# Modulation vectors 2, 3 and 4 of the first layer: products on GpSimd and sums on ScalarE in place of VectorE's running sums

## The chip, the cores and the metric

The kernel runs on one core of one Trainium2 chip. The metric is the device time of one execution in microseconds (us); lower is better. The core has a matrix engine (TensorE, PE in the rows), a vector engine (VectorE, DVE), a scalar engine (ScalarE, ACT), a general engine (GpSimd, POOL) and a queue engine for transfers (SyncE, SP). Each engine runs its own instruction list strictly in order; the lists are tied together by semaphores.

## What is computed

Two transformer blocks of two layers each run one after the other over 256 tokens of width 1024; in the first block a second set of 256 context tokens runs along through the first layer. Everything is modulated by a conditioning vector: six vectors per layer (shift, scale and gate of the mixer, shift, scale and gate of the feed-forward part) come from one matrix product of the vector with `w_mod`, and in the first layer this is done twice, for `c` and for `c_ctx`.

```python
def adaln(cvec, w, b, n):
    m = jax.nn.silu(cvec) @ w[:, : n * D_MODEL] + b[: n * D_MODEL]
    return jnp.split(m, n, axis=-1)

# first block, first layer, for the tokens and, with cmod, for the context
hl = modulate(rms_norm(x_lat, norm1_g[l]), sh1, sc1)
...
x_lat = x_lat + g1 * mixer_merge(pa, o, pc, P, lam_init)
h2 = modulate(rms_norm(x_lat, norm2_g[l]), sh2, sc2)
x_lat = x_lat + g2 * conv_ffn(h2, P)
```

The change concerns `g1` (vector 2), `sh2` (vector 3) and `sc2` (vector 4) of the first layer, for both conditioning vectors. The first is wanted by the residual after the mixer's output product, the other two by the second normalisation of the layer.

## The kernel before

Activations lie transposed in SBUF: 128 channels on the partitions, tokens along the row, eight such tiles (`KT`) for the width of 1024. Weights come in blocks of 128x1024 or a little less through a ring of four buffers that SyncE fills. Each block is split into a rounded high part (ScalarE, `split`, L1053) and a low rest (VectorE, `split`, L1389, written back into the ring), and a product of weights is three matmuls per tile (L817 to L819). ScalarE's split may start when TensorE has finished the product three splits earlier.

`stage_order` writes one list of stages by hand, and every engine walks this list and issues its own part of each stage (`walk`). `Weave.product` puts the two halves of a weight product into the list and, after each half, one beat: the next step of all tasks that hang behind a product, run beside it (the 31 taps of the convolution, the attention pipeline) or run steadily. The steady task is `mod_stages`. So what an engine does between two halves of a product is fixed, and an engine that waits holds up all that stands later in its list.

A modulation vector is not made with a matmul here (vector 0 of the first layer excepted). For each tile `k` of a vector, a row `n` of `MODS`, a block `w` of 128x1024 transposed weights is loaded by a GpSimd queue into one of two buffers (`modring`, `load` in `gpsimd_program`), and VectorE multiplies it with the conditioning vector spread over all partitions (`rows[0]`, `rows[1]`) and sums along the row in the same instruction (`mod` in `vector_program`, L1413, with `mod_scratch` as the unused output). In the first layer each row is done for two vectors. When the eighth tile is done, the bias is added (L1421). GpSimd's `mod` waits for VectorE (`mod_taken`) and issues the load two rows on. Rows 0 to 7 are done at the very start, rows 8 to 31 are vectors 2, 3 and 4 of the first layer, rows 32 to 39 its vector 5, then come the other layers. `mod_stages` places one row behind every second half of a product: row 8 behind the first half of the first product.

GpSimd also spreads the key scales (`qk_root`, L1888), multiplies with the cosines of the rotary embedding (`qk_rot`, L1895) and makes the low part of the feed-forward activations (`hid_split`, L1901). VectorE works through the taps (L1509), the rotary sums (L1563 from PSUM, L1567 within SBUF) and the splits.

```python
    def mod(n):                                     # gpsimd_program
        if n >= EARLY_MODS and n + 2 < len(MODS):
            q.wait_ge(*at("mod_taken", n))
            load(n + 2)
```

Of the kernel before, what the change touches and what calls it, by code (L numbers as in the profile page):

```python
# [13 lines left out]
ACT = mybir.ActivationFunctionType  # L14
# [4 lines left out]
KT = D // P  # L19
# [182 lines left out]
MODS = mod_plan()  # L202
EARLY_MODS = KT
LAST_CTX_MOD = max(m for m, mod in enumerate(MODS) if 1 in mod[3])
MODS_OF = [[m for m, mod in enumerate(MODS) if mod[0] == layer] for layer in range(4)]
# [255 lines left out]
def mod_stages():  # L461


    first = list(range(EARLY_MODS, MODS_OF[0][-1] + 1))
    second = list(range(MODS_OF[0][-1] + 1, LAST_CTX_MOD + 1))
    third = list(range(LAST_CTX_MOD + 1, MODS_OF[2][-1] + 1))
    yield from one_each([("mod", m) for m in first + second], 1)
    yield [("row_load",)]
    yield from ([], [], [], [("row",)])
    for n in range(0, len(third), 2):  # L470
        yield [("mod", third[n])]
        yield [("mod", m) for m in third[n + 1:n + 2]]
        yield []
    yield from one_each([("mod", m) for m in MODS_OF[3]], 2)
# [566 lines left out]
def scalar_program(nc, prog, m, order):  # L1041
# [27 lines left out]
    def product(gi, part):  # L1069
        for t in SPLITS_AT[gi] if part == 0 else ():  # L1070
            split(t)

    def root(layer, which, event):
        n = 2 * T if layer == 0 or (layer, which) == (1, 1) else T
        act(m.dots[:, 7:8], eps, ACT.Sqrt)
        q.wait_ge(*at(*event))
        act(m.roots["x"][:, 0:n // P], m.banks.of("norm", layer, which)[:, 0:n // P], ACT.Sqrt, bias=eps, scale=1.0 / D).then_inc(
            *made.inc("drained", "norm", layer, which))
# [279 lines left out]
    def branch_out(layer, c, i):  # L1358
# [3 lines left out]

    stages = dict(start=start, product=product, norm=norm, final=final, lam=lam, row=row, conv_gate=conv_gate, qk_raw=qk_raw,
                  qk_root=qk_root, v_out=v_out, u_out=u_out, vg_out=vg_out, vg_norm=vg_norm, gmlp=gmlp,
# [8 lines left out]
def vector_program(nc, prog, m, order):  # L1373
# [32 lines left out]
    def mod(n):  # L1406
        layer, which, k, vectors = MODS[n]
        w = m.early[KT + n] if n < EARLY_MODS else m.modring[n % 2]
        q.wait_ge(*at("mod_landed", n))
        for vec in vectors:  # L1410
            q.wait_ge(*at("row", vec))
            own()
            i = stt(m.mod_scratch[:], w[:, 0:D], 1.0, m.rows[min(vec, 1)][:], ALU.mult, ALU.mult,  # L1413
                    accum_out=m.mod(layer, which, k, vec % 2))
            i.then_inc(*made.inc(*(["mod_taken", n] if vec == vectors[-1] else [])))
        if k == KT - 1:
            own()
            base = layer * NT2 + which * KT
            for vec in vectors:
                g = m.mods[:, base:base + KT, vec % 2]  # L1420
                i = tt(g, g, m.c("b_mod", KT, base), ALU.add)  # L1421
            i.then_inc(*made.inc("mods", layer, which))

    def norm(layer, which):
# [399 lines left out]
    def branch_out(layer, c, i):  # L1824
# [9 lines left out]
        for b in (1, 2):  # L1834
# [5 lines left out]

    stages = dict(start=start, product=product, mod=mod, norm=norm, final=final, lam=lam, conv_in=conv_in, tap=tap,
                  conv_centre=conv_centre, conv_root=conv_root, conv_norm=conv_norm, qk_root=qk_root, qk_norm=qk_norm,
# [9 lines left out]
def gpsimd_program(nc, prog, m, a, order):  # L1852
# [19 lines left out]
    def mod(n):  # L1872
        if n >= EARLY_MODS and n + 2 < len(MODS):
            q.wait_ge(*at("mod_taken", n))
            load(n + 2)

    def row_load():
# [33 lines left out]
    def forget_rows(layer, hd):  # L1911
        q.wait_ge(*at("drained", "forget_rows", layer, hd))
        for c0, n, base in ((0, P, 0), (P, T, P)):
# [4 lines left out]

    stages = dict(start=start, mod=mod, row_load=row_load, qk_root=qk_root, qk_rot=qk_rot, hid_split=hid_split, tile_raw=tile_raw,
                  forget_rows=forget_rows)  # L1920
# [205 lines left out]
```

## Time and profile before

| | us |
|---|---|
| median of 3 runs | 2289.73 |
| lowest, highest | 2285.88, 2290.07 |
| the profiled execution | 2293.07 |
| its span, first to last instruction | 2291.8 |
| TensorE busy | 2023.2 |
| VectorE busy | 1524.9 |
| ScalarE busy | 901.2 |
| GpSimd busy | 276.4 |

The profile is of one execution. Busy shares over the whole span mix stages with different limits, so the rows below are mostly of the stretch from 92 to 361 us, in which rows 8 to 31 of the modulation are made: the first input products and the convolution's gate (92 to 118 us), keys and queries (118 to 188), values and attention (188 to 299), and the end of the mixer (299 to 361), up to the output product.

### The profile page before, as it was taken

Reading aid. Unit: us, or ns where it says so; the run is one execution under the profiler, and the core shown is the slowest. Engines: PE = TensorE matmul, PEld = TensorE weight load, DVE = VectorE, ACT = ScalarE, POOL = GpSimd, SP = SyncE. Lnnn points to the kernel's source line nnn. Section 1 sums busy time; section 2 is a strip of 40 time slices with the busy share of each in tenths; the row PEclk is TensorE's granted clock in tenths of the full one; section 3 lists DMA queues with packets and bytes.
Section 4 is the critical chain, followed back from the end, with each engine's and each line's share of the span. In section 5 each row is a group of like instructions: output and inputs, shape, how many; then the busy total and the mean of one; then the engine's idle time right before and its main releaser. Section 6 shows DMA issues by size and latency. Waiting matters only on the chain.

```text
span 2291.8 us, 30749 instructions
## 1 busy us (share of the span) xinstructions
PE 2023.2 (88%) x12376; PEld 1758.0 (77%) x12376; DVE 1524.9 (67%) x2742; ACT 901.2 (39%) x1513; POOL 276.4 (12%) x343
## 2 busy tenths in 40 slices
PE   4887658799999979768999998999999998899998
PEld 4775537587788668568999886768999886768998
DVE  3697768976687678788866475546456476546445
ACT  2323432332133143434454444524444444524443
POOL 0020000122122102011210110001210110000220
PEclk9999868899999979879999999999999999999999
DMA  8232113346765734155654332234554342234543
GB/s 321 70 133 93 63 52 134 129 176 217 261 234 206 259 141 157 64 205 203 244 182 176 134 138 74 84 127 161 184 186 175 134 147 83 71 122 159 187 167 133
DMA packets 70494, 354.29 MB, mean 155 GB/s; under 512 B 7504, under 2 KB 11984, under 8 KB 48080
## 3 DMA queue, kind: packets, MB, share of 16 engines
q1 hardware_dynamic: 43712, 255.32, 30.8%
q0 software_dynamic: 26640, 97.01, 11.8%
q8 instruction: 98, 1.61, 0.3%
q14 instruction: 44, 0.36, 0.0%
HBM read 351.24 MB, written 1.05 MB: 154 GB/s over the span
## 4 chain that ended last, share of the span: by engine, by line
PE 57%; DVE 28%; ACT 6%; DMA 5%; issue 3%; SPq 1%; POOL 0%; DVEq 0%; ACTq 0%
PE psum L817 15%; PE psum L819 15%; PE psum L818 15%; DVE sb_mod_scratch L1413 6%; DVE r_ring L1389 5%; DMA sb_modring<-w_modT 4%; PE psum L860 3%; ACT sb_hi L1053 3%; PE psum L844 3%; DVE sb_tmp L1509 2%; PE psum L766 1%; DVE sb_tmp L1454 1%; ACT sb_tmp L1328 1%; PE psum L875 1%; DVE sb_cols L1608 1%
## 5 line engine op out<-in xcount | busy, mean ns | idle before, releaser
L817 PE MATMUL psum<-r_h_hi,sb_hi 128*128 128x256 f32 (+1 forms) x2608 | 833.3, 320 | 51.8 <-DVE r_h_lo L1446 24.8
L1389 DVE TENSOR_TENSOR r_ring<-sb_ring,sb_hi 128x1024 fp32r<-128x1024 f32 (+3 forms) x490 | 558.2, 1141 | 436.3 <-ACT sb_hi L1053 435.5
L819 PE MATMUL psum<-r_h_hi,r_ring 128*128 128x256 f32 (+1 forms) x2608 | 808.3, 310 | 0.0
L818 PE MATMUL psum<-r_h_lo,sb_hi 128*128 128x256 f32 (+1 forms) x2480 | 765.3, 309 | 0.0
L1053 ACT ACTIVATE sb_hi<-sb_ring 128x1024 fp32r<-128x1024 f32 (+3 forms) x490 | 477.6, 976 | 612.2 <-PE psum L819 554.6
L817 PEld LDWEIGHTS psum<-r_h_hi,sb_hi 128*128 128x128 f32 x2608 | 502.1, 193 | 124.8 <-issue 61.6
L819 PEld LDWEIGHTS psum<-r_h_hi,r_ring 128*128 128x128 f32 x2608 | 503.4, 193 | 26.0
L818 PEld LDWEIGHTS psum<-r_h_lo,sb_hi 128*128 128x128 f32 x2480 | 480.0, 194 | 21.8
L1413 DVE SCALAR_TENSOR_TENSOR sb_mod_scratch<-sb_modring,sb_crow 128x1024 f32<-128x1024 f32 x224 | 287.3, 1283 | 70.8 <-DMA sb_modring<-w_modT 56.6
L817 PE MATMUL psum<-r_arena,sb_hi 128*128 128x256 f32 (+1 forms) x704 | 221.1, 314 | 10.7 <-DVE r_ring L1389 10.5
L819 PE MATMUL psum<-r_arena,r_ring 128*128 128x256 f32 (+1 forms) x704 | 219.1, 311 | 0.0
L818 PE MATMUL psum<-r_arena,sb_hi 128*128 128x256 f32 (+1 forms) x704 | 219.1, 311 | 0.0
L1901 POOL TENSOR_TENSOR r_arena<-sb_tmp,r_arena 128x256 fp32r<-128x256 f32 (+1 forms) x88 | 122.9, 1396 | 688.3 <-ACT r_arena L1268 688.0
L1866 POOL DMA_DIRECT2D sb_modring<-w_modT x176 | 96.7, 549 | 894.8 <-DVE sb_mod_scratch L1413 769.3
L817 PEld LDWEIGHTS psum<-r_arena,sb_hi 128*128 128x128 f32 x704 | 133.4, 189 | 24.4 <-DVE r_ring L1389 16.9
L819 PEld LDWEIGHTS psum<-r_arena,r_ring 128*128 128x128 f32 x704 | 133.5, 190 | 8.3
L818 PEld LDWEIGHTS psum<-r_arena,sb_hi 128*128 128x128 f32 x704 | 133.6, 190 | 7.7
L860 PE MATMUL psum<-sb_mix,sb_ring 128*128 128x256 f32 (+1 forms) x288 | 84.7, 439 | 5.1 <-DVE sb_tmp L1832 5.1
L860 PEld LDWEIGHTS psum<-sb_mix,sb_ring 128*128 128x128 f32 (+1 forms) x288 | 54.6, 208 | 34.6 <-issue 19.9
L1261 ACT ACTIVATE sb_tmp<-sb_tmp 128x512 f32<-128x512 f32 (+1 forms) x44 | 23.1, 525 | 141.0 <-DVE sb_tmp L1680 141.0
L1509 DVE SCALAR_TENSOR_TENSOR sb_tmp<-sb_arena,sb_params,sb_tmp 128x512 f32<-128x512 f32 (+1 forms) x120 | 76.3, 678 | 0.0
L844 PE MATMUL psum<-sb_hi,r_h_hi 128*128 128x512 f32 (+4 forms) x208 | 57.6, 380 | 20.2 <-ACT sb_arena L1149 9.5
(246 smaller groups left out, 2079.8 us busy)
## 6 DMA issues: line engine op xcount, KB each, us to landing
sb_ring<-w_stream SPq DMA_DIRECT2D x174, 1024.0 KB, 4.8
sb_modring<-w_modT POOLq DMA_DIRECT2D x176, 512.0 KB, 4.1
sb_ring<-w_stream SPq DMA_DIRECT2D x64, 704.0 KB, 4.0
sb_arena<-w_mod SPq DMA_DIRECT2D x8, 512.0 KB, 13.0
sb_ring<-w_stream SPq DMA_DIRECT2D x4, 912.0 KB, 4.5
sb_ring<-w_stream SPq DMA_DIRECT2D x6, 512.0 KB, 3.6
sb_ring<-w_stream SPq DMA_DIRECT2D x4, 768.0 KB, 4.1
sb_ring<-w_stream SPq DMA_DIRECT2D x4, 640.0 KB, 3.8
```

Source lines behind the costliest of these rows:

```text
L817: mm(m.now[:, 0:n], hi[:, k, :], z_hi, start=begin, stop=False)
L818: mm(m.now[:, 0:n], hi[:, k, :], z_lo, start=False, stop=False)
L819: i = mm(m.now[:, 0:n], lo[:, k, :], z_hi, start=False, stop=end)
L844: i = mm(m.token_banks[tt][:, 0:ncol], z[:, tt * P:(tt + 1) * P], w[:, k, 0:ncol], start=begin, stop=end)
L860: i = mm(bank[:, 0:T], w[r0:r1, k, part * P:(part + 1) * P], m.mix[r0:r1, k, 0:T], start=n == 0, stop=n == 2)
L1053: act(m.high(grp), m.weights(grp)[0], ACT.Copy).then_inc(*highs.inc("hi", t))
L1261: act(t, t, ACT.Silu).then_inc(*made.inc("act", layer, j))
L1389: tt(rounded, plain, m.high(grp).bitcast(F32), ALU.subtract).then_inc(*lows.inc("lo", t))
L1413: i = stt(m.mod_scratch[:], w[:, 0:D], 1.0, m.rows[min(vec, 1)][:], ALU.mult, ALU.mult, accum_out=m.mod(layer, which, k, vec % 2))
L1509: stt(y, a, m.p1("conv_w", 1, i * TAPS + d), y, ALU.mult, ALU.add).then_inc(*made.inc("tap", layer, d, i))
L1866: nc.gpsimd.dma_start(m.modring[n % 2][:], src).then_inc(*landed[n % 2].dma("mod_landed", n))
L1901: tt(lo, t, hi.bitcast(F32), ALU.subtract).then_inc(*made.inc("hid_low", layer, j))
```

## The change

The 24 rows 8 to 31 leave VectorE. GpSimd multiplies the block with the first vector into `mod_scratch` and with the second in place; ScalarE copies each product onto itself with a running sum into the modulation column. In the list, row `n` gets its products where it was, and its sums (`mod_sum`) one row later, in front of the next row's products; the load two rows on is issued behind the sums. VectorE adds the bias in the stage of the eighth sum, and waits for it there. One more beat is spent behind row 31, so that rows 32 and up stand one beat later.

```diff
+GPSIMD_MODS = [m for m, mod in enumerate(MODS) if mod[0] == 0 and mod[1] in (2, 3, 4)]
...
 def mod_stages():
-    first = list(range(EARLY_MODS, MODS_OF[0][-1] + 1))
+    first = list(range(GPSIMD_MODS[-1] + 1, MODS_OF[0][-1] + 1))
...
+    for n, m in enumerate(GPSIMD_MODS):
+        yield [("mod_sum", m - 1)] * (n > 0) + [("mod", m)]
+        yield []
+    yield [("mod_sum", GPSIMD_MODS[-1])]
     yield from one_each([("mod", m) for m in first + second], 1)
...
+    def mod_sum(n):
+
+        layer, which, k, vectors = MODS[n]
+        for vec in vectors:
+            p = m.modring[n % 2] if vec else m.mod_scratch
+            q.wait_ge(*at("mod_product", n, vec))
+            act(p[:], p[:], ACT.Copy, accum_out=m.mod(layer, which, k, vec)).then_inc(*made.inc("mod_sum", n, vec))
+        prog.events[("mod_taken", n)] = prog.events[("mod_sum", n, 1)]
...
     def mod(n):
         layer, which, k, vectors = MODS[n]
+        if n in GPSIMD_MODS:
+            return
...
+    def mod_sum(n):
+        if MODS[n][2] == KT - 1:
+            q.wait_ge(*at("mod_sum", n, 1))
+        add_bias(n)
...
     def mod(n):
-        if n >= EARLY_MODS and n + 2 < len(MODS):
+        if n in GPSIMD_MODS:
+            w = m.modring[n % 2]
+            q.wait_ge(*at("mod_landed", n))
+            q.wait_ge(*at("row", 1))
+            q.wait_ge(*at(*(("mod_sum", n - 1, 0) if n > GPSIMD_MODS[0] else ("mod_taken", n - 1))))
+            tt(m.mod_scratch[:], w[:], m.rows[0][:], ALU.mult).then_inc(*made.inc("mod_product", n, 0))
+            q.wait_ge(*made.now())
+            tt(w[:], w[:], m.rows[1][:], ALU.mult).then_inc(*made.inc("mod_product", n, 1))
+        elif n >= EARLY_MODS and n + 2 < len(MODS):
             q.wait_ge(*at("mod_taken", n))
             load(n + 2)
+
+    def mod_sum(n):
+        q.wait_ge(*at("mod_taken", n))
+        load(n + 2)
```

## Rows read from the trace of the kernel before

**Rows 1.** The page, part 1: span, and busy time of each engine.

```profile
span 2291.8 us, 30749 instructions
PE 2023.2 (88%) x12376; PEld 1758.0 (77%) x12376; DVE 1524.9 (67%) x2742; ACT 901.2 (39%) x1513; POOL 276.4 (12%) x343
```

**Rows 2.** The chain of work, 91 to 361 us, shares by line.

```profile
by line: DVE sb_mod_scratch L1413 16.5%; DVE sb_tmp L1509 11.8%; DVE sb_cols L1608 5.1%; PE psum L844 4.9%; PE psum L817 4.7%; PE psum L818 4.6%; PE psum L819 4.5%; PE psum L965 4.2%; DVE r_ring L1389 3.9%; DVE sb_tmp L1623 3.7%; PE psum L7
```

**Rows 3.** Busy time by stretch: length; PE, PEld, DVE, ACT, POOL; PE clock; DMA.

```profile
92.00:118.00 26.00, 26.00 (x115) 20.99 (x114) 23.33 (x35) 7.17 (x10) 2.64 (x5) 1.00 0.47 162
118.00:188.00 70.00, 63.96 (x307) 51.53 (x307) 66.78 (x107) 21.34 (x36) 13.91 (x19) 0.95 0.36 128
188.00:299.00 111.00, 73.74 (x332) 52.07 (x330) 80.80 (x173) 46.12 (x97) 4.89 (x9) 0.85 0.20 72
299.00:361.00 62.00, 32.74 (x160) 27.52 (x160) 38.12 (x90) 20.04 (x35) 3.49 (x7) 0.66 0.17 59
```

**Rows 4.** GpSimd's timeline, load issues behind rows 8, 13, 21 and 28.

```profile
94.37 0.53 POOL L1866 DMA_DIRECT2D sb_modring<-w_modT  x1 [87.72 <-DVE sb_mod_scratch L1413]
...
118.25 0.53 POOL L1866 DMA_DIRECT2D sb_modring<-w_modT  x1 [5.35 <-DVE sb_mod_scratch L1413]
...
188.03 0.60 POOL L1866 DMA_DIRECT2D sb_modring<-w_modT  x1 [8.19 <-DVE sb_mod_scratch L1413]
...
298.73 0.54 POOL L1866 DMA_DIRECT2D sb_modring<-w_modT  x1 [10.67 <-DVE sb_mod_scratch L1413]
```

**Rows 5.** VectorE's waits, 92 to 361 us: total, times, longest.

```profile
DVE sb_mix L1627 <- PE psum L965: 23.8, 6, 9.0
DVE r_ring L1389 <- ACT sb_hi L1053: 17.5, 9, 2.6
```

**Rows 6.** VectorE by line, 118 to 188 us: busy, mean ns, idle before.

```profile
L1509 DVE SCALAR_TENSOR_TENSOR sb_tmp<-sb_arena,sb_params,sb_tmp 128x512 f32<-128x512 f32 x33 | 27.6, 874 | 0.0
L1413 DVE SCALAR_TENSOR_TENSOR sb_mod_scratch<-sb_modring,sb_crow 128x1024 f32<-128x1024 f32 x16 | 19.6, 1225 | 1.2
L1389 DVE TENSOR_TENSOR r_ring<-sb_ring,sb_hi 128x1024 fp32r<-128x1024 f32 x8 | 9.7, 1216 | 1.0 <-ACT sb_hi L1053 1.0
L1567 DVE TENSOR_TENSOR sb_arena<-sb_arena,sb_tmp 128x256 f32<-128x256 f32 x7 | 4.1, 580 | 0.7
L1563 DVE TENSOR_TENSOR sb_arena<-psum,sb_const 128x256 f32<-128x256 f32 x7 | 2.9, 416 | 0.0
...
L1413 DVE DVE_READ_ACCUMULATOR sb_mod_scratch<-sb_modring,sb_crow 128x1 f32 x16 | 1.3, 82 | 0.0
```

**Rows 7.** GpSimd: two lone products on its timeline, two groups of 0 to 362.

```profile
494.93 1.28 POOL L1901 TENSOR_TENSOR r_arena<-sb_tmp,r_arena 128x512 fp32r<-128x512 f32 x1 [2.14 <-ACT r_arena L1268]
...
1180.39 0.74 POOL L1901 TENSOR_TENSOR r_arena<-sb_tmp,r_arena 128x256 fp32r<-128x256 f32 x1 [1.78 <-ACT r_arena L1268]
...
L1895 POOL TENSOR_TENSOR sb_tmp<-sb_tmp,sb_const 128x256 f32<-128x256 f32 x7 | 5.2, 737 | 1.8 <-DVE sb_tmp L1555 1.6
L1888 POOL COPY sb_k_wide<-sb_root_k 128x512 f32<-128x512 f32 x4 | 4.1, 1022 | 9.6 <-DVE sb_root_k L1549 9.6
```

**Rows 8.** Timelines of GpSimd and VectorE around 703 and 1178 us.

```profile
702.92 1.30 POOL L1901 TENSOR_TENSOR r_arena<-sb_tmp,r_arena 128x512 fp32r<-128x512 f32 x1
702.57 2.75 DVE L1389 TENSOR_TENSOR r_ring<-sb_ring,sb_hi 128x1024 fp32r<-128x1024 f32 x1 [0.50 <-ACT sb_hi L1053]
...
1177.54 1.06 POOL L1901 TENSOR_TENSOR r_arena<-sb_tmp,r_arena 128x256 fp32r<-128x256 f32 x1 [3.42 <-ACT r_arena L1268]
1177.95 0.48 DVE L1678 SCALAR_TENSOR_TENSOR sb_tmp<-psum,sb_params,sb_tmp 128x255 f32<-128x255 f32 x1
```

**Rows 9.** ScalarE's timeline: two splits of weights, and one accumulator read.

```profile
100.87 1.06 ACT L1053 ACTIVATE sb_hi<-sb_ring 128x1024 fp32r<-128x1024 f32 x1 [4.50 <-PE psum L819]
...
106.55 1.06 ACT L1053 ACTIVATE sb_hi<-sb_ring 128x1024 fp32r<-128x1024 f32 x1 [4.13 <-PE psum L819]
...
185.83 0.19 ACT L1209 ACTIVATION_READ_ACCUMULATOR sb_tmp<-psum,sb_cols,sb_q_scale 128x1 f32 x1
```

More of the change, by code:

```diff
@@ L1361, in branch_out @@
         act(m.h_hi_r[:, j, 0:T], m.half[3 * (j % 2)], ACT.Copy).then_inc(*made.inc("y_high", layer, j))
-    stages = dict(start=start, product=product, norm=norm, final=final, lam=lam, row=row, conv_gate=conv_gate, qk_raw=qk_raw,
+    stages = dict(start=start, product=product, mod_sum=mod_sum, norm=norm, final=final, lam=lam, row=row, conv_gate=conv_gate, qk_raw=qk_raw,
                   qk_root=qk_root, v_out=v_out, u_out=u_out, vg_out=vg_out, vg_norm=vg_norm, gmlp=gmlp,
@@ L1415, in mod, with add_bias @@
             i.then_inc(*made.inc(*(["mod_taken", n] if vec == vectors[-1] else [])))
+        add_bias(n)
+    def add_bias(n):
+        layer, which, k, vectors = MODS[n]
         if k == KT - 1:
@@ L1422, in mod @@
             i.then_inc(*made.inc("mods", layer, which))
+    def mod_sum(n):
+        if MODS[n][2] == KT - 1:
+            q.wait_ge(*at("mod_sum", n, 1))
+        add_bias(n)
     def norm(layer, which):
@@ L1839, in branch_out @@
             *made.inc("y_low", layer, j))
-    stages = dict(start=start, product=product, mod=mod, norm=norm, final=final, lam=lam, conv_in=conv_in, tap=tap,
+    stages = dict(start=start, product=product, mod=mod, mod_sum=mod_sum, norm=norm, final=final, lam=lam, conv_in=conv_in, tap=tap,
                   conv_centre=conv_centre, conv_root=conv_root, conv_norm=conv_norm, qk_root=qk_root, qk_norm=qk_norm,
@@ L1917, in forget_rows @@
         i.then_inc(*made.inc("cmask", layer, hd))
-    stages = dict(start=start, mod=mod, row_load=row_load, qk_root=qk_root, qk_rot=qk_rot, hid_split=hid_split, tile_raw=tile_raw,
+    stages = dict(start=start, mod=mod, mod_sum=mod_sum, row_load=row_load, qk_root=qk_root, qk_rot=qk_rot, hid_split=hid_split, tile_raw=tile_raw,
                   forget_rows=forget_rows)
```

## The prediction

> **What bounds the kernel now.** I read in this order: the busy shares of the page, the chain of work around the change, the same stretch cut into stages, then single instructions on VectorE and GpSimd. Over the whole span TensorE leads and GpSimd is nearly free (12%) [rows 1]; these shares invite the change, and they are averages over unlike stages. The change touches only modulation rows 8 to 31 (a row is one 128x1024 block of weights, multiplied by two vectors and summed). Row 8 is taken at 94.4 us, row 13 at 118.3, row 21 at 188.0, row 28 at 298.7 [rows 4], row 31 before the last stage below ends. In the chain from 91 to 361 us VectorE's running sums (L1413) are the largest single entry, 16.5%, ahead of the convolution taps (L1509) and ahead of each matmul line [rows 2]. So here VectorE, not TensorE, sets the time, and taking work from it is not idle. By stage [rows 3]: at 92 to 118 us VectorE is busy 23.3 of 26 us, but TensorE has no gap at all; at 118 to 188 VectorE is busy 66.8 of 70 and is the bound; at 188 to 299 (attention) it is busy 80.8 of 111, and waits most for TensorE's attention values and for ScalarE's rounded weights [rows 5]; at 299 to 361 (end of the mixer) it is busy 38.1 of 62 in a chain that passes through all engines.
>
> **What is removed.** One row costs VectorE two passes of 1.225 us with an accumulator read of 0.08 us behind each, and successive instructions overlap a little: some 2.5 us a row on the clock of the timeline, so 24 rows are about 60 us of VectorE. Not all of that is on the path: 5 rows lie in the first stage, 8 in the second, 7 in the third, 3 in the fourth (row 8 is already multiplied long before, because its weights and both vectors are there). The bias adds stay.
>
> **What is added.** On GpSimd two products of 128x1024 a row. No row shows that width. Without a neighbour, 128x256 took 0.74 us and 128x512 took 1.28 us [rows 7]: 0.54 us for each further 256 columns, so 0.74 + 3 x 0.54 = 2.4 us (an estimate), 4.8 us a row, 115 us in all. Bounds: the slope alone gives 2.2, twice the 512 price 2.6. The Trainium skill's GPSIMD Engine Reference (Performance versus the Vector engine) gives 4497 ns for 2048 columns, 2.25 us by halving; with it the sum below would be some 4 us lower. On ScalarE two copies with a running sum a row: 1.06 us for a 128x1024 copy and 0.19 us for reading the accumulator [rows 9], about 1.15 us each when pipelined, 2.3 us a row, 55 us in all. ScalarE is busy 7.2 of 26, 21.3 of 70 and 46.1 of 111 us in the first three stages [rows 3], so the time itself fits; its place matters, below. The issue of the next load (0.53 us, [rows 4]) now stands on GpSimd behind ScalarE's sum, and in front of the next row's products.
>
> **The price that is not in the busy times.** When a GpSimd product of 1.30 us began at 702.92, a VectorE subtraction with both inputs in SBUF, 1.22 on average in the second stage [rows 6], took 2.75: it gave nothing while the product ran. A VectorE instruction with one input in PSUM, during a product at 1177.5, kept its 0.48 us [rows 8]. So two kinds of VectorE work exist: with two SBUF inputs (taps, splits of weights, the rotary add L1567) it excludes GpSimd's products, with PSUM inputs it doesn't. The Trainium skill states the same exclusion as a lock for the whole instruction (SBUF, section Who interferes with whom) and advises to keep what would be blocked off the critical path; the trace agrees (2.75 against 1.22 + 1.30). If the two shared the port instead, stage two below would come out near its old length, but row 702.57 rules that out.
>
> **Stage by stage.** *92 to 118 (rows 9 to 13).* Now each row is a circle: load issue 0.53, product 2.4, a VectorE split that takes its turn 1.14, product 2.4, ScalarE's sum 1.15, some 0.2 of handing over: 7.8 us. TensorE gives a product of weights every 5.7 us (ScalarE's splits wait for it, at 100.87 and 106.55 [rows 9]). ScalarE waits in order, and behind its wait stand the splits for TensorE and the drains of the k heads. It was ahead: a split is needed two products later, 11.4 us less 1.06 and 1.2 for the two parts of the split, 9 us of cover. 4 to 5 rows x 2.1 = 9 us late at the start of the next stage. TensorE is covered, but the k drains, and with them VectorE's next stage, aren't: +9. Bounds 0 (cover holds) and +11.
> *118 to 188 (8 rows).* What excludes each other: 33 taps x 0.69 (0.87 in the row, which holds today's blocking [rows 6]) = 22.8, 8 splits x 1.14 = 9.1, 7 rotary adds x 0.43 = 3.0, together 34.9 us of VectorE; on GpSimd 16 x 2.4 = 38.4, 7 rotary products x 0.74 and 4 copies x 0.76 to 1.02 [rows 7], together 47. Sum 82 against 70: +12 if all else hides. If nothing hides, VectorE's 66.8 less 21 of sums plus 47 is 93: +23. I take +16, as VectorE's instructions with PSUM inputs (the rotary one alone is 2.9 us here [rows 6]) coincide in part, and +2 for the wait that VectorE now makes before the bias add of vector 2: +18.
> *188 to 299 (7 rows, 15.8 us each).* Saved at most 7 x 2.5 = 17, blocked at most 7 x 4.8 = 34: bounds -17 and +17. Of each row's two products the first should fall where VectorE waits for ScalarE's exponentials (up to 2.6 us, [rows 5]), and the second should meet the split behind that wait: about 2.4 lost for 2.5 saved. VectorE's wait before the bias of vector 3 adds some 2, since ScalarE's sums stand behind two exponentials: +2.
> *299 to 361 (rows 29 to 31).* Saved at most 7.5. Against it: the normalisation of the gate, with SBUF inputs throughout, meets the products of row 28 (about 5); and row 31 is multiplied only after ScalarE has summed row 30, and both engines then wait for its sum ahead of the convolution's normalisation. Three circles of 7.8 us fit hardly better than the three rows before. Bounds -7.5 and +7: I take +4.
> *Later.* Rows 32 and up move one step later in the weave (half a weight product); two of them still stand behind the convolution's normalisation, one between the last residual and the second norm. Cost zero, covered by the same neighbours; without that cover one row, 2.5 us.
> Sum: 9 + 18 + 2 + 4 = +33 us. The profiled execution took 2293.07 with a span of 2291.8; it would become 2326. It lies 3.3 above the median of the runs, 2289.73, so I predict 2289.73 + 33 = 2323.
>
> **The rivals.** *Faster.* In attention both products fall under VectorE's waits (23.8 us for TensorE's values and 17.5 us for ScalarE's splits in 92 to 361 [rows 5]), and the first stage's lag is eaten by its cover: 0 + 12 - 17 - 7 = -12, about 2278. It decides if less than 2.5 us is blocked per row in attention; for it speaks VectorE's idle 30 of 111 us there, against it that GpSimd starts when ScalarE allows, not when VectorE rests. *No change.* The blocking takes back just what was freed, and GpSimd's circle is hidden: 2290. *The circle becomes the bound.* GpSimd's products, its old work and ScalarE's sums in one chain set every row, also at 188 to 299, because the in-order waits of four engines add: all upper bounds, 11 + 23 + 17 + 7 = +58, about 2348; for it speaks that every one of 48 products has a wait on another engine. TensorE's granted clock, 0.85 and 0.66 in the last two stages [rows 3], could fall further if it waits more; it is not priced, as TensorE is off the chain there.
>
> **How the numbers follow.** A measurement of this kernel can tell about 0.2%, 4.6 us, from no change. Forecast (2300 to 2338): 0.70. Circle as the bound (2338 to 2360): 0.15. No change: 0.07. Faster: 0.08. Range 2298 to 2346: it leaves out the faster case, most of the unchanged one and the end of the circle. Faster 0.08, same 0.07, slower 0.85.
>
> **What the profile after would show.** GpSimd busy near 276 + 115 = 390 us and more, as waits for the port are in its records; VectorE's line for the sums 48 instructions shorter; taps and splits between 95 and 340 us with durations up to 0.69 + 2.4 and 1.14 + 2.4 us. ScalarE waiting for GpSimd's products ahead of its splits in the first stage. The second norm about 33 later, and everything behind it shifted by that alone. I would be wrong if a 128x1024 product takes under 2 us, if taps keep 0.69 us beside it, or if the stretch 188 to 299 shrinks by over 10 us.

## The result, and the profile after

The changed kernel takes 2322.14 us (median of 4 runs, 2319.26 to 2325.16), the kernel before 2289.9 beside it (2285.88 to 2294.6): a ratio of 1.0146, 95% interval 1.0123 to 1.017, so about 32 us slower. The profiled execution took 2321.81 against 2293.07, 28.7 more, and its span grew by the same 28.7. The second normalisation of the layer comes at 441.3 us in place of 412.0; behind it only 0.6 us comes back. So all of it arose in the stretch that the change touches.

Part 1 of the page, after (busy time of each engine, against [rows 1]):

```profile
span 2320.5 us, 30775 instructions
PE 2038.7 (88%) x12376; PEld 1767.1 (76%) x12376; DVE 1540.3 (66%) x2646; ACT 950.2 (41%) x1609; POOL 405.9 (17%) x391
```

VectorE carries 96 instructions less (48 sums, 48 accumulator reads) and is busy for 15 us *more*: what was taken from VectorE came back to it as time in which it stood blocked, as the rows below show. GpSimd's groups (line, operation, count, busy us, mean ns, idle before), after:

```profile
L1905 POOL TENSOR_TENSOR sb_modring<-sb_modring,sb_crow 128x1024 f32<-128x1024 f32 x24 | 67.4, 2807 | 1.9
L1903 POOL TENSOR_TENSOR sb_mod_scratch<-sb_modring,sb_crow 128x1024 f32<-128x1024 f32 x24 | 58.1, 2421 | 43.3 <-DVE sb_mod_scratch L1429 42.8
```

Where the time was lost is read from four instructions that both traces have, at the borders of the prediction's stages (differences are taken before rounding):

| same instruction | before | after | later by | in this stage | forecast (bounds) |
|---|---|---|---|---|---|
| first convolution tap | 117.9 | 126.1 | 8.2 | first: +8.2 | +9 (0 to 11) |
| 33rd tap instruction | 187.6 | 205.7 | 18.0 | keys: +9.8 | +18 (12 to 23) |
| first statistics of the gate's normalisation | 298.4 | 320.3 | 21.9 | attention: +3.9 | +2 (-17 to 17) |
| ScalarE's 23rd split of weights | 360.5 | 389.8 | 29.3 | end of the mixer: +7.4 | +4 (-7.5 to 7) |

TensorE's granted clock is read from the same traces, from 92 us on and cut at the same splits as the experiments below (1.00 is the 2.4 GHz level throughout, a lower mean has stretches of 1.2 GHz in it). It was 1.00, 0.94, 0.88 and 0.69 in the four stages before, and 0.91, 0.87, 0.83 and 0.65 after. TensorE, busy throughout the first stage before, has 2.5 us of gaps in it after, as this row shows (length; PE, PEld, DVE, ACT, POOL; PE clock; DMA):

```profile
92.00:126.50 34.50, 31.96 (x130) 25.60 (x130) 19.07 (x11) 17.67 (x30) 25.07 (x12) 0.91 0.38 137
```

In the keys VectorE is the bound (busy for 67.0 of 69.5 us), so it is not the clock that sets the time there. What the lower clock cost in the attention and at the end of the mixer, no run separates from the rest.

*First stage.* GpSimd's timeline, after (start us, us, engine, line, operation, names, and in brackets the idle time before it with what ended it):

```profile
103.36 0.60 POOL L1891 DMA_DIRECT2D sb_modring<-w_modT  x1 [1.48 <-ACT sb_modring L1084]
103.98 2.41 POOL L1903 TENSOR_TENSOR sb_mod_scratch<-sb_modring,sb_crow 128x1024 f32<-128x1024 f32 x1
106.47 3.27 POOL L1905 TENSOR_TENSOR sb_modring<-sb_modring,sb_crow 128x1024 f32<-128x1024 f32 x1
111.22 0.60 POOL L1891 DMA_DIRECT2D sb_modring<-w_modT  x1 [1.48 <-ACT sb_modring L1084]
```

ScalarE's timeline, after, of the same row:

```profile
109.77 1.06 ACT L1084 ACTIVATE sb_modring<-sb_modring 128x1024 f32<-128x1024 f32 x1 [2.20 <-POOL sb_modring L1905]
110.74 0.19 ACT L1084 ACTIVATION_READ_ACCUMULATOR sb_modring<-sb_modring 128x1 f32 x1
110.83 1.04 ACT L1058 ACTIVATE sb_hi<-sb_ring 128x1024 fp32r<-128x1024 f32 x1
```

One turn takes 111.22 - 103.36 = 7.86 us: issue, product, product with a VectorE split inside, sum, issue. ScalarE waits 2.20 us for the product, and TensorE's split of weights stands right behind it. In [rows 9] the same splits came 5.7 us apart, and it was TensorE that ScalarE waited for.

*Keys.* VectorE's groups, after, between two splits of weights that are 60.2 us apart before and 69.5 after (126.5 to 196 us):

```profile
L1534 DVE SCALAR_TENSOR_TENSOR sb_tmp<-sb_arena,sb_params,sb_tmp 128x512 f32<-128x512 f32 x27 | 38.9, 1480 | 0.0
L1403 DVE TENSOR_TENSOR r_ring<-sb_ring,sb_hi 128x1024 fp32r<-128x1024 f32 x7 | 14.0, 2002 | 0.1
L1592 DVE TENSOR_TENSOR sb_arena<-sb_arena,sb_tmp 128x256 f32<-128x256 f32 x6 | 8.0, 1333 | 0.6
L1588 DVE TENSOR_TENSOR sb_arena<-psum,sb_const 128x256 f32<-128x256 f32 x6 | 2.5, 413 | 0.0
L1441 DVE TENSOR_TENSOR sb_mods<-sb_mods,sb_const 128x8 f32<-128x8 f32 x2 | 2.4, 1250 | 0.1
```

And the same groups before in that stretch (118 to 178 us; [rows 6] has the longer one):

```profile
L1509 DVE SCALAR_TENSOR_TENSOR sb_tmp<-sb_arena,sb_params,sb_tmp 128x512 f32<-128x512 f32 x28 | 23.1, 865 | 0.0
L1413 DVE SCALAR_TENSOR_TENSOR sb_mod_scratch<-sb_modring,sb_crow 128x1024 f32<-128x1024 f32 x14 | 17.2, 1225 | 1.0
L1389 DVE TENSOR_TENSOR r_ring<-sb_ring,sb_hi 128x1024 fp32r<-128x1024 f32 x7 | 8.5, 1216 | 1.0 <-ACT sb_hi L1053 1.0
L1567 DVE TENSOR_TENSOR sb_arena<-sb_arena,sb_tmp 128x256 f32<-128x256 f32 x6 | 3.6, 606 | 0.6
L1421 DVE TENSOR_TENSOR sb_mods<-sb_mods,sb_const 128x8 f32<-128x8 f32 x2 | 0.2, 165 | 0.0
```

The sums gave back 17.2 us and 1.1 of accumulator reads. The taps grew by 15.8 (27 of them against 28), the splits by 5.5, the rotary adds by 4.4, the two bias adds by 2.2: 27.9. The balance, +9.6, is the stage (+9.3 on this cut). The rotary instruction with a PSUM input (L1588) kept its 0.41 us, as in [rows 6].

*Attention.* VectorE's column instruction, for which ScalarE's exponentials wait, before (178 to 278.2 us) and after (196 to 298):

```profile
L1610 DVE SCALAR_TENSOR_TENSOR sb_cols<-sb_cols,sb_q_scale 128x2 f32<-128x2 f32 x12 | 1.9, 161 | 0.4
...
L1635 DVE SCALAR_TENSOR_TENSOR sb_cols<-sb_cols,sb_q_scale 128x2 f32<-128x2 f32 x12 | 9.0, 750 | 0.4
```

It grew by 7.1 us, the taps by 9.2 (20.0 to 29.2, two more of them), a scaling of 128x256 by 1.8 (L1621, now L1646), the splits by only 0.9 (7.3 to 8.2). VectorE's waits for ScalarE in front of the splits stayed (12.4 and 12.7 us).

*End of the mixer.* VectorE's timeline, after:

```profile
325.86 0.34 DVE L1606 RECIPROCAL sb_cols<-sb_cols 128x1 f32<-128x1 f32 x4 [3.78 <-ACT sb_cols L1174]
326.24 3.91 DVE L1609 TENSOR_SCALAR sb_arena<-sb_arena,sb_cols 128x256 f32<-128x256 f32 x4
...
350.18 2.06 DVE L1563 TENSOR_TENSOR r_mix<-sb_mix,r_h_hi 128x512 fp32r<-128x512 f32 x1 [0.69 <-ACT r_h_hi L1181]
...
370.33 0.25 DVE L1441 TENSOR_TENSOR sb_mods<-sb_mods,sb_const 128x8 f32<-128x8 f32 x2 [3.29 <-ACT sb_modring L1084]
370.68 1.23 DVE L1429 SCALAR_TENSOR_TENSOR sb_mod_scratch<-sb_modring,sb_crow 128x1024 f32<-128x1024 f32 x1
371.83 0.08 DVE L1429 DVE_READ_ACCUMULATOR sb_mod_scratch<-sb_modring,sb_crow 128x1 f32 x1
371.95 1.23 DVE L1429 SCALAR_TENSOR_TENSOR sb_mod_scratch<-sb_modring,sb_crow 128x1024 f32<-128x1024 f32 x1
373.10 0.08 DVE L1429 DVE_READ_ACCUMULATOR sb_mod_scratch<-sb_modring,sb_crow 128x1 f32 x1
373.10 1.28 DVE L1554 TENSOR_TENSOR sb_tmp<-sb_tmp,psum 128x512 f32<-128x512 f32 x2
```

The gate's normalisation waits 3.78 us (0.92 before) for a root of ScalarE in front of which two sums stand (321.49 to 323.7), then its scaling takes 3.91 (1.38 before) beside a product, and the rounding 2.06 (0.69). The bias add of vector 4 waits 3.29 us for the sum of row 31, and row 32 stands between that and the convolution's normalisation at 373.10.

### The profile page after: what moved, and what is told of

It is laid out like the page before. It is cut to its first block, busy times and chain, and to the rows that moved or that the text cites. A ratio compares the mean times of both kernels' runs of the same rounds, so it can differ in the third digit from the quotient of the medians.

```text
span 2320.5 us, 30775 instructions
## 1 busy us (share of the span) xinstructions
PE 2038.7 (88%) x12376; PEld 1767.1 (76%) x12376; DVE 1540.3 (66%) x2646; ACT 950.2 (41%) x1609; POOL 405.9 (17%) x391
## 4 chain that ended last, share of the span: by engine, by line
PE 53%; DVE 29%; ACT 7%; DMA 5%; issue 3%; POOL 2%; SPq 1%; DVEq 0%
PE psum L822 14%; PE psum L823 13%; PE psum L824 13%; DVE r_ring L1403 6%; DVE sb_mod_scratch L1429 5%; DMA sb_modring<-w_modT 4%; PE psum L865 3%; DVE sb_tmp L1534 3%; ACT sb_hi L1058 3%; PE psum L849 2%; DVE sb_tmp L1479 1%; ACT sb_tmp L1223 1%; PE psum L880 1%; ACT sb_tmp L1342 1%; PE psum L771 1%
## 5 line engine op out<-in xcount | busy, mean ns | idle before, releaser
L1403 DVE TENSOR_TENSOR r_ring<-sb_ring,sb_hi 128x1024 fp32r<-128x1024 f32 (+3 forms) x490 | 576.5, 1178 | 445.5 <-ACT sb_hi L1058 444.6
L1429 DVE SCALAR_TENSOR_TENSOR sb_mod_scratch<-sb_modring,sb_crow 128x1024 f32<-128x1024 f32 x176 | 229.9, 1307 | 63.4 <-DMA sb_modring<-w_modT 52.7
L1534 DVE SCALAR_TENSOR_TENSOR sb_tmp<-sb_arena,sb_params,sb_tmp 128x512 f32<-128x512 f32 (+1 forms) x120 | 102.2, 895 | 0.0
L865 PE MATMUL psum<-sb_mix,sb_ring 128*128 128x256 f32 (+1 forms) x288 | 79.9, 420 | 4.9 <-DVE sb_tmp L1857 4.9
L1946 POOL TENSOR_TENSOR sb_tmp<-sb_tmp,sb_const 128x256 f32<-128x256 f32 x22 | 26.7, 1215 | 296.0 <-ACT sb_tmp L1294 296.0
```

The source lines that it names most:

```text
L865: i = mm(bank[:, 0:T], w[r0:r1, k, part * P:(part + 1) * P], m.mix[r0:r1, k, 0:T], start=n == 0, stop=n == 2)
L1403: tt(rounded, plain, m.high(grp).bitcast(F32), ALU.subtract).then_inc(*lows.inc("lo", t))
L1534: stt(y, a, m.p1("conv_w", 1, i * TAPS + d), y, ALU.mult, ALU.add).then_inc(*made.inc("tap", layer, d, i))
L1946: tt(m.half[4 + n % 4], m.half[n % 4], m.cos1, ALU.mult).then_inc(*made.inc("tile_cos", layer, name))
```

## The experiments

All runs are cut alike: at the starts of ScalarE's 9th, 16th, 22nd, 23rd and 31st split of weights, which every kernel has in the same order. Two of these rows, from ScalarE's timeline, after:

```profile
126.49 1.04 ACT L1058 ACTIVATE sb_hi<-sb_ring 128x1024 fp32r<-128x1024 f32 x1
...
389.79 1.04 ACT L1058 ACTIVATE sb_hi<-sb_ring 128x1024 fp32r<-128x1024 f32 x1
```

This cut ends the keys at 178 and the attention at 278 us before, 10 and 20 us earlier than the prediction's stages, so the gate's normalisation counts to the end of the mixer here. The execution is the profiled one. What is left behind the 31st split takes 1860.4 to 1872.3 us in these 13 executions, in no order that the edits explain (1864.2 before, 1863.7 after), so the stages say more than the totals of single executions.

| kernel | first | keys | attention | end | output product | execution |
|---|---|---|---|---|---|---|
| before | 117.8 | 60.2 | 100.2 | 82.4 | 67.0 | 2293.07 |
| after | 126.5 | 69.5 | 102.0 | 91.8 | 67.1 | 2321.81 |
| neither products nor sums | 119.1 | 53.5 | 84.8 | 78.7 | 67.0 | 2267.09 |
| products alone | 119.1 | 68.4 | 115.4 | 87.3 | 67.0 | 2320.81 |
| writes in place of products | 118.8 | 60.7 | 86.7 | 80.8 | 67.0 | 2275.91 |
| sums alone | 116.7 | 55.0 | 91.4 | 81.3 | 67.0 | 2276.52 |
| rows 8 to 12 changed | 127.0 | 62.8 | 84.5 | 78.0 | 67.0 | 2286.39 |
| rows 13 to 20 changed | 118.6 | 67.1 | 90.3 | 77.9 | 67.0 | 2284.24 |
| rows 21 to 27 changed | 118.1 | 60.9 | 102.8 | 85.7 | 67.4 | 2308.47 |
| rows 28 to 31 changed | 117.7 | 59.5 | 99.5 | 91.8 | 67.0 | 2305.94 |
| earlier rows | 118.0 | 53.5 | 100.0 | 82.4 | 67.0 | 2282.61 |
| empty beat | 117.3 | 60.1 | 83.9 | 77.7 | 67.0 | 2270.02 |
| empty beat and earlier rows | 116.2 | 53.5 | 83.9 | 78.2 | 67.0 | 2267.78 |

The theory is that of the prediction: products on GpSimd exclude VectorE's instructions with two SBUF inputs, and in the first stage the circle through ScalarE holds up TensorE's splits. Its rivals: it is the sums on ScalarE that cost the time, or merely that GpSimd is busy.

**What the rows are worth at most.** In the kernel before, VectorE's two running sums of rows 8 to 31 become two tiny instructions, so that the work is nowhere.

```diff
-            i = stt(m.mod_scratch[:], w[:, 0:D], 1.0, m.rows[min(vec, 1)][:], ALU.mult, ALU.mult,
-                    accum_out=m.mod(layer, which, k, vec % 2))
+            if n in SKIPPED:        # rows 8 to 31
+                i = ts(m.mod(layer, which, k, vec % 2), w[:, 0:1], 1.0, None, ALU.mult)
+            else:
+                i = stt(m.mod_scratch[:], w[:, 0:D], 1.0, m.rows[min(vec, 1)][:], ALU.mult, ALU.mult,
+                        accum_out=m.mod(layer, which, k, vec % 2))
```

> Leaves out the products and sums of rows 8 to 31: VectorE copies one column of the block in place of each sum, all else as before, so three modulation vectors are wrong. It shows what VectorE's 60 us are worth on the path with nothing in their place. Theory (VectorE is the bound from the keys on, the price of the change is the port and the circle of waits): keys stage, between ScalarE's 9th and 16th split of weights, from 60 to 43 us; attention 8 to 17 us shorter; end of the mixer 4 to 7 shorter; in all 2250 to 2262. Rival (the freed time is off the path anyway): 2283 to 2292.

Measured 2267.09 beside 2293.26 on the same chip, one execution each: 26 us, of some 60 us of VectorE's busy time. (This is 5 us above the range expected by the theory, and the next three runs lie 4 to 9 above theirs; all four are on the theory's side of the rival.) By stages nothing in the first, 6.7 in the keys, 15.4 in the attention, 3.7 in the end. The keys gave far less than their 18.3 us of sums, because TensorE takes over there: in its chain of waits from 119 to 173 us the lines are TensorE's, and VectorE waits for it.

```profile
by line: PE psum L845 21.4%; PE psum L818 18.3%; PE psum L820 17.9%; PE psum L819 17.2%; PE psum L767 10.2%; PE psum L902 6.6%; PE psum L908 4.8%; ACT sb_hi L1054 2.0%; ACT sb_tmp L1125 0.9%; ACT sb_arena L1120 0.7%; ACT sb_tmp L1118 0.7%; 
```

So with the order of all else as it was, another home for these rows could save at most some 26 us.

**Products alone.** On top of that, GpSimd makes both products of every row, and nobody sums them.

```diff
+        if n in SKIPPED:
...
+            tt(m.mod_scratch[:], w[:], m.rows[0][:], ALU.mult).then_inc(*made.inc())
+            q.wait_ge(*made.now())
+            tt(m.mod_scratch[:], w[:], m.rows[1][:], ALU.mult).then_inc(*made.inc("mod_products", n))
...
```

> As no_rows, with GpSimd's two products of 128x1024 a row (both into mod_scratch), but no sums on ScalarE and no wait of any engine for the products; results are not used. Theory (port): keys stage near the 69 us of the change, attention 100 to 104, end of the mixer 85 to 90, but the first stage as before, since there is no circle over ScalarE: in all 2298 to 2312. Rival (waits in the engines' order are the price, not the port): as no_rows, 2250 to 2265.

Measured 2320.81, the time of the whole change, although the sums are gone. That the totals agree is chance: the first stage is 7.4 us shorter than in the change and the end 4.5, the attention 13.4 longer. Keys 68.4 of 69.5, attention even 115.4. The first stage stays at 119.1: without ScalarE in the turn there is no circle that holds up a split. In the attention the products now start when VectorE's tiny instructions release the buffer, right on its scaling of the attention values (VectorE's, then GpSimd's timeline, products alone):

```profile
203.78 2.25 DVE L1627 TENSOR_SCALAR sb_tmp<-sb_tmp,sb_cols 128x512 f32<-128x512 f32 x1
206.06 2.71 DVE L1629 SCALAR_TENSOR_TENSOR sb_tmp<-sb_tmp,sb_cols 128x512 f32<-128x512 f32 x1
...
203.38 2.35 POOL L1884 TENSOR_TENSOR sb_mod_scratch<-sb_modring,sb_crow 128x1024 f32<-128x1024 f32 x1
205.81 2.41 POOL L1886 TENSOR_TENSOR sb_mod_scratch<-sb_modring,sb_crow 128x1024 f32<-128x1024 f32 x1
```

Unhindered, these two take 0.48 and 0.75 us. Here each ends just behind the product beside it (these end at 205.73 and 208.22). The first of them has only one large input in SBUF, beside a column; the theory, which speaks of two SBUF inputs, does not cover it.

**Writes in place of products.** Each row's products become six fills of `mod_scratch`, which keep GpSimd busy but read nothing.

```diff
-            tt(m.mod_scratch[:], w[:], m.rows[0][:], ALU.mult).then_inc(*made.inc())
-            q.wait_ge(*made.now())
-            tt(m.mod_scratch[:], w[:], m.rows[1][:], ALU.mult).then_inc(*made.inc("mod_products", n))
+            for i in range(6):
+                q.wait_ge(*made.now())
+                nc.gpsimd.memset(m.mod_scratch[:], 0.0).then_inc(*made.inc(*(["mod_products", n] if i == 5 else [])))
```

> As products_only, with six memsets of 128x1024 on GpSimd in place of the two products: about the same 5 us of GpSimd a row, and nothing read from SBUF. Theory (a GpSimd instruction that reads SBUF excludes VectorE's instructions with two SBUF inputs, one that only writes doesn't): taps at 0.70 us, and stages up to 8 us longer than in no_rows, where the rotary products stand behind the memsets; 2252 to 2270. Rival (any busy GpSimd holds VectorE back): as products_only, 2298 to 2312.

Measured 2275.91, and here are GpSimd's group of fills, one row of its timeline, and the taps that VectorE worked through meanwhile:

```profile
L1886 POOL MEMSET sb_mod_scratch<- 128x1024 f32 x144 | 138.5, 962 | 50.4 <-DVE sb_mod_scratch L1419 42.4
...
135.82 6.02 POOL L1886 MEMSET sb_mod_scratch<- 128x1024 f32 x6
...
140.38 1.41 DVE L1515 SCALAR_TENSOR_TENSOR sb_tmp<-sb_arena,sb_params,sb_tmp 128x512 f32<-128x512 f32 x2
```

GpSimd is busy longer than with the products (138.5 us against 123 with the products alone), and two taps beside it still take 1.41 us. The keys lose 7 us against the run without rows: VectorE waits there for TensorE's results (2.74 us at 139.59), which hang on GpSimd's rotary products and copies, and these stand behind the fills; that is read from the order, not tested. That GpSimd is busy costs little here; that it reads SBUF is what costs the instructions with two SBUF inputs. The Trainium skill says just this (SBUF, section Who interferes with whom): an instruction of VectorE with two SBUF inputs contends with a GpSimd instruction that reads SBUF, not with one that only writes. The traces agree: 1.41 us for two taps beside a fill, 3.86 beside a product, as VectorE's and GpSimd's rows after show:

```profile
137.18 3.86 DVE L1534 SCALAR_TENSOR_TENSOR sb_tmp<-sb_arena,sb_params,sb_tmp 128x512 f32<-128x512 f32 x2
...
137.76 2.73 POOL L1905 TENSOR_TENSOR sb_modring<-sb_modring,sb_crow 128x1024 f32<-128x1024 f32 x1
```

The scaling with one large input is another case: in the run with fills it waits, too, up to the end of a fill. VectorE's and GpSimd's rows, writes in place of products:

```profile
189.33 1.21 DVE L1627 TENSOR_SCALAR sb_tmp<-sb_tmp,sb_cols 128x512 f32<-128x512 f32 x1
...
184.24 6.02 POOL L1886 MEMSET sb_mod_scratch<- 128x1024 f32 x6
```

It took 1.21 us in place of 0.48, and the sixth fill ended at 190.26. So a part of the 9 us that this run lies above the run without rows may be due to the fills themselves.

**Sums alone.** The change without GpSimd's products: ScalarE sums the raw weights.

```diff
-            p = m.modring[n % 2] if vec else m.mod_scratch
-            q.wait_ge(*at("mod_product", n, vec))
+            p = m.modring[n % 2]
+            q.wait_ge(*at("mod_landed", n))
+            q.wait_ge(*made.now())
```

> The change without GpSimd's products: ScalarE sums the loaded block itself, twice, in the place of the change, so three vectors are wrong. Theory (ScalarE has room, and its wait is long only because of the products): first stage within 2 us of before, keys stage 43 to 50, end of the mixer 78 to 84, in all 2252 to 2272. Rival (sums in ScalarE's order, in front of splits, exponentials and roots, are the price): 2300 to 2320.

Measured 2276.52 (one execution): 9 us above the run without rows (6.6 of it in the attention, 2.6 at the end, where the sums stand before exponentials and roots), and the first stage is not held up (116.7). So neither half alone delays the first stage, and both together do, by 8.7: the circle. The sums are not the main price.

**The change part by part.** `GPSIMD_MODS` holds a part of the rows; the others stay with VectorE, which here also waits for the last sum of the part.

```diff
-GPSIMD_MODS = [m for m, mod in enumerate(MODS) if mod[0] == 0 and mod[1] in (2, 3, 4)]
+GPSIMD_MODS = list(range(8, 13))       # or 13 to 20, 21 to 27, 28 to 31
...
+    yield from one_each([("mod", m) for m in range(EARLY_MODS, GPSIMD_MODS[0])], 1)
...
-        if MODS[n][2] == KT - 1:
+        if MODS[n][2] == KT - 1 or n == GPSIMD_MODS[-1]:
             q.wait_ge(*at("mod_sum", n, 1))
```

> The change for rows 8 to 12 alone (the first stage), the others on VectorE. Theory (circle of load issue, product, split, product and sum, 7.9 us against 5.7 for a product of weights): ScalarE's 9th split of weights 8 to 9 us later, and the lag stays to the end, +7 to +10. Rival (the cover of two products of weights absorbs it, and the lag comes from later rows): within 3 us of before at the end.

> The change for rows 13 to 20 alone. Theory (port): the stretch between ScalarE's 9th and 16th split grows from 60 to 67 to 71 us, total +6 to +12. Rival (with the first stage on time, the products fall into gaps): 54 to 61 us, total -6 to +1.

> The change for rows 21 to 27 alone. Theory (one product of two hidden under VectorE's wait, the other at the price of what is saved): total -3 to +5. Rival (both hidden): -8 to -17.

> The change for rows 28 to 31 alone. Theory (port in the gate's normalisation, and the circle ahead of the convolution's normalisation): total +5 to +9. Rival (the end's growth in the whole change was handed down from earlier stages): -3 to +3.

In their own stages the four parts cost 9.2, 6.9, 2.6 and 9.4 us, 28.1 together, where the whole change has 29.2 on the same cut: the price is paid where the rows stand, and little comes from one part upon another. But no total came out as expected. Beside 2284.09 for the kernel before on the same chip, one execution each, they lie 2.3, 0.2, 24.4 and 21.9 us higher, where +7 to +10, +6 to +12, -3 to +5 and +5 to +9 had been expected. With rows 21 to 27 or 28 to 31 changed, the 31st split is only 7.3 and 7.9 us later than in the profiled kernel before, which itself took 9 us longer than the 2284.09; another 8.1 and 4.9 us arose behind that split. What is not of the stages is not explained. With rows 8 to 12 or 13 to 20 changed, the *later* stages, whose rows were VectorE's as before, shrank from 100.2 to 84.5 and 90.3, and from 82.4 to 78. In these kernels the beat spent behind the last changed row puts all later rows of VectorE one beat later. (With rows 21 to 27 changed the beat moves rows 28 and up as well, but the end did not shrink, 85.7; that stays open.) VectorE's timeline, before, and then with rows 8 to 12 changed:

```profile
207.63 1.23 DVE L1389 TENSOR_TENSOR r_ring<-sb_ring,sb_hi 128x1024 fp32r<-128x1024 f32 x1 [2.21 <-ACT sb_hi L1053]
```

```profile
203.26 1.23 DVE L1430 SCALAR_TENSOR_TENSOR sb_mod_scratch<-sb_modring,sb_crow 128x1024 f32<-128x1024 f32 x1
204.41 0.08 DVE L1430 DVE_READ_ACCUMULATOR sb_mod_scratch<-sb_modring,sb_crow 128x1 f32 x1
204.53 1.23 DVE L1404 TENSOR_TENSOR r_ring<-sb_ring,sb_hi 128x1024 fp32r<-128x1024 f32 x1
```

Before, VectorE waits 2.21 us for ScalarE to do two exponentials and the split; one beat later, the row's sums lie in that very wait. The next runs test this.

**Earlier rows, and an empty beat.** First, rows 8 to 18 in front of the stages in which VectorE is the bound, all on VectorE:

```diff
+    start = list(range(EARLY_MODS + 6, EARLY_MODS + 11))
+    first = list(range(EARLY_MODS + 11, MODS_OF[0][-1] + 1))
...
+    yield from one_each([("mod", m) for m in start], 1)
+    yield from [[]] * 12
...
-    w.order += [("mod", m) for m in range(EARLY_MODS)]
+    w.order += [("mod", m) for m in range(EARLY_MODS + 6)]
```

> The kernel before with all sums on VectorE, but rows 8 to 13 moved up behind row 7, where VectorE waits 19 us for the first matrix product of the modulation; rows 14 to 18 take the places of 8 to 12, the six places of 13 to 18 stay empty, row 19 and up stand as before. Theory (VectorE is the bound among keys and queries and idle at 52 to 71 us): 6 x 2.5 us come off the keys stage, 2273 to 2280, with up to 4 us lost if the last of the early rows lands late. Rival (another engine takes over at once in the keys stage): 2284 to 2292.

The keys take 53.5 us, exactly as without the rows, and the rest is unchanged; the time is 2288.35 beside 2288.87 (medians of 12 and 17 executions), ratio 0.9986 (0.9967 to 1.0004). The stage gained 6.7 us, and what reached the end can't be told from nothing. So the expected time was missed, and the time that the rival gave came true without its reason, as the keys did shrink; where the gain went is not shown. Then one empty beat in the kernel before, alone and with the earlier rows:

```diff
-    first = list(range(EARLY_MODS, MODS_OF[0][-1] + 1))
+    keys = list(range(EARLY_MODS, EARLY_MODS + 13))
+    first = list(range(EARLY_MODS + 13, MODS_OF[0][-1] + 1))
...
-    yield from one_each([("mod", m) for m in first + second], 1)
+    yield from one_each([("mod", m) for m in keys], 1)
+    yield []
+    yield from one_each([("mod", m) for m in first + second], 1)
```

> The kernel before with one edit: an empty beat stands in the written order between row 20 and row 21, so that VectorE keeps all its rows and sums, and from row 21 on each row falls one beat later; nothing is left out. The theory: with rows 8 to 12 or 13 to 20 on GpSimd, the attention took 84.5 and 90.3 us in place of 100.2 and the mixer's end 78 in place of 82.4, because the later rows had moved by one beat, into the beat in which VectorE otherwise waits 2.2 to 2.6 us for ScalarE's exponential and split. So the first stage and the keys stay (117.8 and 60.2), the attention takes 84 to 91 us, the end 77 to 79, and the time falls by 13 to 20 us, to some 2270 to 2277. The rival: those two runs gained there because VectorE came to the attention with less left over, having lost its earlier rows; then a beat alone gives nothing, and the attention stays at 98 to 102 and the time at 2286 to 2293.

> The empty beat together with the earlier rows: rows 8 to 13 stand ahead of the products, 14 to 18 at the first beats, then a pause, and from row 19 on each row falls one beat later than in the kernel with the earlier rows alone; nothing is left out. The theory of the beat, with the 6.7 us that the keys gained from the earlier rows: keys at 53 to 55, attention at 84 to 91, end at 77 to 79, 20 to 27 us in all, to some 2263 to 2270. The rival, that the beat gives nothing: 2284 to 2290, as with the earlier rows alone. A third way: the 6.7 us of the keys are given back in the attention, since VectorE is the same amount of work behind there; then the time is that of the empty beat alone within 3 us.

The empty beat alone: 2276.12 beside 2291.51 (medians of 6 and 11), ratio 0.9935 (0.9916 to 0.9954). With the earlier rows: 2268.33 (of 5), ratio 0.9905 (0.9893 to 0.9917). Both are in the expected ranges. The attention takes 83.9 us with all its sums on VectorE, no more than without any rows (84.8). VectorE's timeline, empty beat:

```profile
201.55 1.23 DVE L1416 SCALAR_TENSOR_TENSOR sb_mod_scratch<-sb_modring,sb_crow 128x1024 f32<-128x1024 f32 x1
202.71 0.08 DVE L1416 DVE_READ_ACCUMULATOR sb_mod_scratch<-sb_modring,sb_crow 128x1 f32 x1
202.71 1.22 DVE L1392 TENSOR_TENSOR r_ring<-sb_ring,sb_hi 128x1024 fp32r<-128x1024 f32 x1
```

VectorE's waits, empty beat, 92 to 339 us (total, times, longest):

```profile
DVE r_ring L1392 <- ACT sb_hi L1056: 3.6, 3, 1.6
```

These were 17.5 us in [rows 5]; 13.9 us of waiting are gone, close to the 15 us that the time fell by. The rival (VectorE had merely less left over) is ruled out, since no row was taken from it. Both kernels beat the kernel before and the changed one; the last is within 2 us of the profiled time of the kernel that leaves the rows out. By the medians it is 7.8 us below the empty beat alone, about the 6.6 that the keys gained, though the two intervals just touch and the profiled executions are only 2.2 apart.

## Why the prediction was right, and where its steps were off

The time (2322.14 against 2323) and the direction were right, by a sum of which one term was almost twice too large and two were about half of what they should be.

- *The bound*: right. VectorE, not TensorE, sets the time in the keys, and its blocked time is the loss there: +9.6 us on VectorE, +9.3 on the stage of the experiments' cut.
- *The unit price*: right. An undisturbed product took 2.34 to 2.42 us where 2.4 was worked out from [rows 7]. That is 4 to 8% above the other estimate, 2.25, which halves a figure of the Trainium skill (GPSIMD Engine Reference, Performance versus the Vector engine). GpSimd was busy for 405.9 us ("390 and more"). Two taps grew from 1.41 to 3.86, a split to 3.95 at 171.05 us. That it is paid by instructions with two SBUF inputs alone was too narrow: the scalings with one large input (0.48 to 2.25 us) paid it as well.
- *First stage*, +9: +8.2, by the circle. It was worked out as 7.8 us and measured as 7.86, and the runs with either half alone, which don't lose this time, show it to be one. The cover for TensorE, which was taken as whole, had a hole: it stood idle for 2.5 us.
- *Keys*, +18: +9.8, below the term's lower bound of 12. The step that failed is mostly what was added on top of the exclusive sum: +4 for VectorE's work with PSUM inputs and +2 for the wait at the bias were not there. The work with PSUM inputs hid, and VectorE stood idle for 0.1 us in front of the bias adds. The exclusive sum itself was 2 to 3 us too large: 82 us, where 79.6 are measured between the borders (69.8 before). It took the spreading of the key scales at 0.76 to 1.02 us of exclusion each, but a record of 1.02 holds GpSimd's own wait (while VectorE rested, the copy at 135.10 in the run with fills took 0.61). Beside the copy at 162.92 us, two taps took 1.71 in place of 1.41, so 0.3 is excluded; four copies at 0.3 bring the sum to 79 or 80 (an estimate). VectorE's and GpSimd's rows after, for that copy:

```profile
162.78 1.71 DVE L1534 SCALAR_TENSOR_TENSOR sb_tmp<-sb_arena,sb_params,sb_tmp 128x512 f32<-128x512 f32 x2
...
162.92 1.02 POOL L1925 COPY sb_k_wide<-sb_root_k 128x512 f32<-128x512 f32 x1 [2.52 <-DVE sb_root_k L1574]
```

- *Attention*, +2: +3.9. The balance was right within its wide bounds, but not the picture of why. What was saved is 15.4 us (the run without the rows), and the change paid that back and more. The second product of a row was to meet the split behind ScalarE's exponentials; the splits grew by 0.9 us in all, and the price was paid by the taps, the scaling and the small column instruction L1635 (7.1 us on the experiments' cut), for which no price had been set. VectorE's wait at the bias was 3.35 us at 254.39, where some 2 were set. The rival *Faster* rested on the opposite, under 2.5 us blocked a row, and fell with it.
- *End of the mixer*, +4: +7.4, just above its upper bound. The three causes named are all in the rows; the wait for ScalarE's root (2.9 more) had not been priced. And row 32 stands in front of the convolution's normalisation, one row behind it, not two, so the wait for row 31's sum and that row lie one behind the other on the path.
- *Later*, 0: right; the second norm is 29.3 us later and the span 28.7 longer.
- The errors in keys (-8), attention (+1.9) and end (+3.4) partly cancel: the traced stages give 29.3 where the sum said 33. The medians are 32 apart, so the agreement within 1 us is partly luck.
- *The circle becomes the bound* (2348) did not happen: in the attention the rows fit.

The prediction saw VectorE's waits for ScalarE's splits (17.5 us, [rows 5]) only as a place for GpSimd's products. They were a place for VectorE's own rows, and one beat reached them. That reading names what should be changed in this kernel.

## What to carry to other kernels

Before moving work to GpSimd, count for the stage that it enters how long VectorE works with two SBUF inputs: in a stage that VectorE bounds, as the keys here, that time and GpSimd's reading time add up, however low GpSimd's busy share over the whole span is (12% here). A row that passes from one engine to another and back is a circle, and its length has to be set against the pace of all that stands behind it on those engines. And where an engine waits regularly for another, try first to put its own waiting work in front of that wait: here one empty beat in the order was worth 15 us, more than half of what dropping the work altogether brings.

## What the hardware showed that was not expected

In these rows the size of the blocked instruction doesn't matter: the price is what is left of the neighbour. VectorE's timeline, after, at two places:

```profile
154.14 2.42 DVE L1441 TENSOR_TENSOR sb_mods<-sb_mods,sb_const 128x8 f32<-128x8 f32 x2
...
311.72 2.52 DVE L1635 SCALAR_TENSOR_TENSOR sb_cols<-sb_cols,sb_q_scale 128x2 f32<-128x2 f32 x1
```

Two bias adds of 128x8 took 2.42 us in place of 0.24, one column instruction of 128x2 took 2.52 in place of 0.16. The products beside them ran for 2.39 us from 154.06 and 2.35 from 311.86. One long GpSimd product is as dear to a short neighbour as to a long one (two taps lost 2.45).

The other surprise is the scaling with one large input (TENSOR_SCALAR, 128x512 f32 within SBUF): it waited for a product (2.25 us) and also for a fill that reads nothing (1.21), against 0.48 alone, while two taps beside fills kept their 1.41 us.
